# Both mixers: gates from padded weights in one sum, and another order of work at the end

## The edit

The gate weights get a padded layout of 36 columns per 128 channels: input gates in columns 0 to 3, forget gates in columns 32 to 35, zeros between. So the input gates come out on partitions 0 to 3 and the forget gates on partitions 32 to 35 of one sum. The attention's first half is turned one step earlier. The sigmoid of the output gate is multiplied in ahead (`gated`), into its own buffer, and `close` is one product per token half; GpSimd makes the inverse norms for two heads at a time; the turned recurrence of the first half goes between the two parts of an output unit and is released in pairs.

```diff
@@ -196,8 +196,8 @@
         WR = sb("WR", [128, 13440], F32R, at=place["WK"])
         HFH = sb("HFH", [128, 22, 256], F32R, at=place["WK"])
         HFL = sb("HFL", [128, 22, 256], F32R, at=place["WK"] + 22 * 1024)
-        GWH = sb("GWH", [128, 64], F32R)
-        GWL = sb("GWL", [128, 64], F32R)
+
+        GWH, GWL = (sb(f"GW{'HL'[z]}", [128, 8, 36], F32R, at=place["WK"] + (13440 + 288 * z) * 4) for z in range(2))
         PS = ctx.enter_context(nc.psum_tensor("PS", [128, 8, 512], F32))
 
 
@@ -375,9 +375,14 @@
         mx.R2 = al(256)
         mx.YD = al(1024).rearrange("p (b n) -> p b n", b=2)
         mx.YM = mx.QK.rearrange("p c n -> p (c n)")[:, 0:1024].rearrange("p (b n) -> p b n", b=2)
+        mx.YS = mx.DQ.rearrange("p h n -> p (h n)").rearrange("p (b n) -> p b n", b=2)
 
         mx.E = [mx.G4[:, 0:384], mx.G4[:, 512:896]]
         mx.SSD, mx.RSD, mx.SSM, mx.RSM = (SM[:, 80 + 8 * z:88 + 8 * z] for z in range(4))
+
+        def gate_weights(l, z):
+
+            return ve(f"gw{l}").rearrange("p (c z n) -> p c z n", c=8, z=2)[:, :, z, :]
 
         def unit_part(u, z):
 
@@ -536,15 +541,19 @@
                 po.tensor_tensor(SM[:, 2 + b:3 + b], part, MH[:, 0:1], ALU.pow).then_inc(s_rs, 1)
             for b in range(2):
                 inverse_rms(SM[:, 12 + b:13 + b], SM[:, b:b + 1], 1024, (s_sq, squared(4, b)), 1.0, s_frs)
+
+            po.wait_ge(s_x, 8)
+            for v in (GWH, GWL):
+                po.memset(v[:, :, :].bitcast(F32), 0.0).then_inc(s_mh, 1)
             for j, stage in enumerate(SECOND):
                 if stage[:3] == "mix":
                     l = int(stage[3])
                     for z in range(2):
                         inverse_rms(mx.RSD[:, 4 * z:4 * z + 4], mx.SSD[:, 4 * z:4 * z + 4], 128, (s_ysq, 8 * l + 4 * z + 4),
                                     1.0 - lam_init(l), s_yrs)
-                    for h in range(4):
-                        inverse_rms(mx.RSM[:, 2 * h:2 * h + 2], mx.SSM[:, 2 * h:2 * h + 2], 128,
-                                    (s_nsq, 8 * l + 2 * h + 2), 1.0, s_nrs)
+                    for z in range(2):
+                        inverse_rms(mx.RSM[:, 4 * z:4 * z + 4], mx.SSM[:, 4 * z:4 * z + 4], 128,
+                                    (s_nsq, 8 * l + 4 * z + 4), 1.0, s_nrs)
                 for b in range(2):
                     inverse_rms_of_halves(SM[:, 6 + b:7 + b], (SM[:, 4 + b:5 + b], SM[:, 26 + b:27 + b]),
                                           post_place(stage)[2] ** -2.0, (s_psq, 4 * j + 2 * b + 2), s_prs)
@@ -1151,12 +1160,9 @@
                 pe_rows(pe, stage, b)
 
             def gates():
-                pe.wait_ge(s_gwl, l + 1)
-                for z in range(2):
-                    for c in range(8):
-                        o = 8 * c + 4 * z
-                        t = three(pe, pair(PS[0:4, 4, z * 256:z * 256 + 256]), (GWH[:, o:o + 4], GWL[:, o:o + 4]), both(c),
-                                  c == 0, c == 7)
+                pe.wait_ge(s_gwl, 2 * l + 2)
+                for c in range(8):
+                    t = three(pe, pair(PS[0:36, 4, 0:256]), (GWH[:, c, :], GWL[:, c, :]), both(c), c == 0, c == 7)
                 t.then_inc(s_gp, 1)
 
             def head(i):
@@ -1289,11 +1295,13 @@
 
             def turn_recurrence(b):
 
-                pe.wait_ge(s_ymn, 8 * l + 4 * b + 4)
-                pe.wait_ge(s_mem, 4 * l + 4)
+                pe.wait_ge(s_ymn, 2 * l + b + 1)
+                pe.wait_ge(*((s_ym, 4 * l + 4) if b else (s_mem, 4 * l + 4)))
                 for i in range(4):
-                    t = pe.transpose(PS[:, 6 + b, i * 128:i * 128 + 128], mx.YM[:, b, i * 128:i * 128 + 128], ident)
-                t.then_inc(s_yt, 1)
+                    t = pe.transpose(PS[:, 6 - 2 * b + i // 2, (i % 2) * 128:(i % 2) * 128 + 128],
+                                     mx.YM[:, b, i * 128:i * 128 + 128], ident)
+                    if i % 2:
+                        t.then_inc(s_yt, 1)
 
             def out(k, b, done=None, before=None):
 
@@ -1351,18 +1359,17 @@
             gate_rows(1, 0)
             decays(1)
             sums(0)
+            turn_attention(0)
             gate_rows(1, 1)
             decays(2)
             sums(1)
-            turn_attention(0)
             turn_attention(1)
             decays(3)
             out(0, 0)
             sums(2)
             sums(3)
             out(1, 0)
-            out(0, 1, s_unit)
-            turn_recurrence(0)
+            out(0, 1, s_unit, lambda: turn_recurrence(0))
             turn_recurrence(1)
             out(2, 0)
             out(3, 0, s_half)
@@ -1789,7 +1796,7 @@
                                (s_ysq, 8 * l + 2 * h + b + 1))
 
                 def attention_turned(z):
-                    ac.wait_ge(s_yt, 4 * l + z + 1)
+                    ac.wait_ge(s_yt, 6 * l + z + 1)
 
                     ac.wait_ge(s_unit, u0 + 11)
                     for i in range(2):
@@ -1798,9 +1805,10 @@
                                       scale=ve(f"yg{l}")[:, c:c + 1]).then_inc(s_oh, 1)
 
                 def recurrence_turned(b):
-                    ac.wait_ge(s_yt, 4 * l + 3 + b)
                     for i in range(4):
-                        ac.activation(HTH[:, b, 4 + i, :], PS[:, 6 + b, i * 128:i * 128 + 128], ACT.Copy,
+                        if i % 2 == 0:
+                            ac.wait_ge(s_yt, 6 * l + 2 + 2 * b + i // 2 + 1)
+                        ac.activation(HTH[:, b, 4 + i, :], PS[:, 6 - 2 * b + i // 2, (i % 2) * 128:(i % 2) * 128 + 128], ACT.Copy,
                                       scale=ve(f"yg{l}")[:, 4 + i:5 + i]).then_inc(s_oh, 1)
 
                 def decays(h):
@@ -1813,7 +1821,9 @@
                         square(mx.YM[:, b, h * 128:h * 128 + 128], mx.SSM[:, 2 * h + b:2 * h + b + 1],
                                (s_nsq, 8 * l + 2 * h + b + 1))
 
-                ac.activation(GWH[:, :], ve(f"gw{l}"), ACT.Copy).then_inc(s_gwh, 1)
+                ac.wait_ge(s_mh, 3)
+                for z in range(2):
+                    ac.activation(GWH[:, :, 32 * z:32 * z + 4], gate_weights(l, z), ACT.Copy).then_inc(s_gwh, 1)
                 for b in range(2):
                     ac.wait_ge(*((s_unit, u0 + 2) if b else (s_r0, 2 * j + 1)))
                     ac.activation(mx.DV[:, b, :], PS[:, 2 * b, :], ACT.Copy).then_inc(s_dv, 1)
@@ -1858,8 +1868,8 @@
                 column(1)
                 outs(1)
                 column(2)
+                weights(2)
                 scores(3)
-                weights(2)
                 probs(3)
                 column(3)
                 outs(2)
@@ -1874,11 +1884,11 @@
                 hi(u0 + 13)
                 decays(1)
                 sums(0)
-                hi(u0 + 14)
+                attention_turned(0)
                 decays(2)
-                attention_turned(0)
                 attention_turned(1)
                 sums(1)
+                hi(u0 + 14)
                 decays(3)
                 ac.wait_ge(s_unit, u0 + 12)
                 for b in range(2):
@@ -2426,8 +2436,10 @@
                 cos, sin, r4 = cs("cos"), cs("sin"), slice(0, 4)
                 dv.memset(mx.QK[:, :, 0:3], 0.0).then_inc(own.up(), 1)
                 dv.memset(mx.MV[:, :, :, 128:129], 1.0).then_inc(s_mv1, 1)
-                dv.wait_ge(s_gwh, l + 1)
-                dv.tensor_tensor(GWL[:, :], ve(f"gw{l}"), GWH[:, :].bitcast(F32), ALU.subtract).then_inc(s_gwl, 1)
+                dv.wait_ge(s_gwh, 2 * l + 2)
+                for z in range(2):
+                    dv.tensor_tensor(GWL[:, :, 32 * z:32 * z + 4], gate_weights(l, z),
+                                     GWH[:, :, 32 * z:32 * z + 4].bitcast(F32), ALU.subtract).then_inc(s_gwl, 1)
 
                 def rotate(i):
                     dst = (mx.DK if i % 2 else mx.DQ)[:, i // 2, :]
@@ -2496,9 +2508,9 @@
                                                 ALU.subtract).then_inc(s_ol, 1)
 
                 def recurrence_turned(b):
-                    dv.wait_ge(s_oh, 8 + 12 * l + 4 * b + 8)
                     for i in range(4):
-                        dv.scalar_tensor_tensor(HTL[:, b, 4 + i, :], PS[:, 6 + b, i * 128:i * 128 + 128],
+                        dv.wait_ge(s_oh, 8 + 12 * l + 4 + 4 * b + (i | 1) + 1)
+                        dv.scalar_tensor_tensor(HTL[:, b, 4 + i, :], PS[:, 6 - 2 * b + i // 2, (i % 2) * 128:(i % 2) * 128 + 128],
                                                 ve(f"yg{l}")[:, 4 + i:5 + i], HTH[:, b, 4 + i, :].bitcast(F32), ALU.mult,
                                                 ALU.subtract).then_inc(s_ol, 1)
 
@@ -2525,25 +2537,31 @@
                     o = PS[:, 4 + h % 2, 0:258].rearrange("p (b n) -> p b n", b=2)
                     dn = SM[:, 64 + 2 * h:66 + 2 * h]
                     dv.wait_ge(s_ms, 4 * l + h + 1)
-                    dv.tensor_scalar(dn, o[:, :, 128], -1.0, None, ALU.mult).then_inc(own.up(), 1)
```

(33 more changed lines are left out.)

## The program it belongs to

```python
def _mlstm(qk, v, o, gates, conv_w, conv_b, gate_b, norm_g):
    ...
    g = (gates + gate_b).reshape(B, NC, CHUNK, 2, ML_HEADS).transpose(3, 0, 4, 1, 2)
    log_i = g[0]
    log_f = jax.nn.log_sigmoid(g[1])
    ...
    h = num / jnp.maximum(jnp.abs(den), jnp.exp(-m))[..., None]
    h = h.transpose(0, 2, 3, 1, 4).reshape(B, S, ML_HEADS, ML_V_DIM)
    h = _rmsnorm(h, norm_g).reshape(B, S, ML_WIDTH)
    return jax.nn.sigmoid(o) * h

def _mixer(h, w_in, w_out, lam_vecs, subln_g, lam_init, conv_w, conv_b, gate_b, ml_norm_g):
    proj = (h @ w_in).astype(jnp.float32)
    da_q, da_k, da_v, ml_qk, ml_v, ml_o, ml_g = jnp.split(proj, SPLIT_IDX, axis=-1)
    y_da = _diff_attention(da_q, da_k, da_v, lam_vecs, subln_g, lam_init)
    y_ml = _mlstm(ml_qk, ml_v, ml_o, ml_g, conv_w, conv_b, gate_b, ml_norm_g)
    y = jnp.concatenate([y_da, y_ml], axis=-1).astype(h.dtype)
    return y @ w_out
```

## Baseline

| what | value |
|---|---|
| median of three runs | 2088.09 us |
| profiled execution | 2086.97 us, span 2085.2 us, mean granted clock 0.984 |
| PE busy | 1946.6 us (93%) |
| VectorE busy | 877.5 us (42%) |
| ScalarE busy | 671.0 us (32%) |
| GpSimd busy | 62.9 us (3%) |
| first mixer, 1288.40 to 1302.00 us | PE busy 13.60, VectorE 6.52, ScalarE 6.46 |
| first mixer, 1302.00 to 1322.00 us | PE busy 20.00, VectorE 16.78, ScalarE 11.85 |
| first mixer, 1322.00 to 1352.00 us | PE busy 29.32, VectorE 25.29, ScalarE 22.52 |
| first mixer, 1352.00 to 1372.00 us | PE busy 18.73, VectorE 15.74, ScalarE 11.33 |
| first mixer, 1372.00 to 1384.00 us | PE busy 10.94, VectorE 10.07, ScalarE 8.32 |

### Its profile

The page is one execution under the profiler, slowest core; times in us unless marked ns, Lnnn a source line. Parts: engine busy times, 40 slices in busy tenths (PEclk is TensorE's granted clock), DMA queues, the critical chain, the costliest instruction groups (busy, mean ns, idle before and its releaser), DMA issues. The chain is left out here.

```text
span 2085.2 us, 36442 instructions
## 1 busy us (share of the span) xinstructions
PE 1946.6 (93%) x16108; PEld 1376.0 (66%) x16108; DVE 877.5 (42%) x1407; ACT 671.0 (32%) x1136; POOL 62.9 (3%) x103
## 2 busy tenths in 40 slices
PE   6998899887989999898879999999999999999998
PEld 6444344445875444444458888878888888877887
DVE  4011111104651111111146665876665665786663
ACT  2000000003430000000044556665555554566552
POOL 0000000000000000000020000010000000011000
PEclk9999999999999999999999999999999999999999
DMA  9999999997569999999965554336555555324551
GB/s 382 425 427 426 427 426 427 426 427 323 225 242 399 426 427 426 427 426 427 426 283 219 197 182 175 129 111 224 190 182 185 205 189 182 142 105 189 185 198 62
DMA packets 57339, 599.41 MB, mean 287 GB/s; under 512 B 6608, under 2 KB 7120, under 8 KB 10320
## 3 DMA queue, kind: packets, MB, share of 16 engines
q1 hardware_dynamic: 56016, 593.52, 70.6%
q10 hardware_dynamic: 1152, 3.41, 0.5%
HBM read 595.86 MB, written 1.05 MB: 286 GB/s over the span
## 5 line engine op out<-in xcount | busy, mean ns | idle before, releaser
L1921 DVE TENSOR_TENSOR SPLIT<-RING,SPLIT 128x2048 fp32r<-128x2048 f32 (+2 forms) x178 | 398.8, 2255 | 141.3 <-ACT SPLIT L1402 141.1
L705 PE MATMUL PS<-RING,WK 128*32 128x512 f32 x800 | 362.7, 607 | 48.8 <-DMA RING<-in_w_down 27.2
L1071 PE MATMUL PS<-HTB,SPLIT 128*128 128x512 f32 x1152 | 402.8, 396 | 0.0
L1402 ACT ACTIVATE SPLIT<-RING 128x2048 fp32r<-128x2048 f32 (+2 forms) x178 | 332.7, 1887 | 44.1 <-DMA RING<-in_units 44.1
L1072 PE MATMUL PS<-HTB,SPLIT 128*128 128x256 f32 x1152 | 320.4, 278 | 0.0
L705 PEld LDWEIGHTS PS<-RING,WK 128*32 128x32 f32 x800 | 85.6, 112 | 289.2 <-issue 255.7
L1071 PEld LDWEIGHTS PS<-HTB,SPLIT 128*128 128x128 f32 x1152 | 216.2, 188 | 50.9
L1548 ACT ACTIVATE WK<-PS 128x128 f32<-128x128 f32 x64 | 17.7, 277 | 718.4 <-PE PS L675 718.4
L1072 PEld LDWEIGHTS PS<-HTB,SPLIT 128*128 128x128 f32 x1152 | 216.7, 188 | 0.2
L675 PE MATMUL PS<-RING,WK 128*32 128x128 f32 x6272 | 203.5, 275 | 11.9 <-issue 11.0
L675 PEld LDWEIGHTS PS<-RING,WK 128*32 128x32 f32 x6272 | 178.0, 110 | 35.8 <-issue 31.9
(11 more groups left out here) (327 smaller groups left out, 2304.1 us busy)
## 6 DMA issues: line engine op xcount, KB each, us to landing
RING<-in_units SPq DMA_DIRECT2D x171, 1024.0 KB, 4.8
RING<-in_w_up SPq DMA_DIRECT2D x54, 2048.0 KB, 37.5
RING<-in_w_down SPq DMA_DIRECT2D x52, 2048.0 KB, 34.7
RING<-in_w_gate SPq DMA_DIRECT2D x44, 2048.0 KB, 34.6
WK<-in_w_gate SPq DMA_DIRECT2D x20, 2048.0 KB, 36.6
WK<-in_w_up SPq DMA_DIRECT2D x10, 2048.0 KB, 40.3
WK<-in_w_down SPq DMA_DIRECT2D x10, 2048.0 KB, 33.1
RING<-in_units SPq DMA_DIRECT2D x4, 768.0 KB, 15.9
```

The costliest lines, as they stand in the source:

```text
L705: t = pe.matmul(PS[32 * i:32 * i + 32, 4 + h, :], mo.HE[:, pb, 32 * f:32 * f + 32], v[:, c, 512 * h:512 * h + 512], start=f == 0, stop=f == 3)
L1071: pe.matmul(out.rearrange("p (z b n) -> p z b n", z=2, b=2), wh, HTB[:, :, :, c, :], start=start, stop=False)
L1402: ac.activation(unit_part(u, 0), loaded(u), ACT.Copy).then_inc(s_hi, 1)
L1921: dv.tensor_tensor(unit_part(u, 1), loaded(u), unit_part(u, 0).bitcast(F32), ALU.subtract).then_inc(s_lo, 1)
```

## A guess before measuring

The prediction took PE, through the number of products it issues and its few waits, to bound both mixers: 5.6 us (gates) + 2.0 us (order) = 7.6 us, from 2088.1 to 2080.5 us, range 2077.5 to 2083.5 us.

## On the chip

About level: a run takes 0.4% less time than it did.

The kernel after takes 2079.59 us as the median of seven runs (2077.41 to 2081.19), beside 2087.33 us for the kernel before in the same comparison (2083.74 to 2090.83). The ratio is 0.996, with a 95% interval of 0.995 to 0.9969. That is 7.7 us less by the medians; 2080.5 us had been forecast.

A forecast was written before the change was run, and what follows sets the result against it.

The forecast's parts named there:

- main term: Gates of both mixers: padded columns halve the 96 products; 24 x 0.117 = 2.8 us per mixer, 5.6 us in all.
- second term: End of each mixer: the new order keeps about 1.0 of 1.2 us per mixer, 2.0 us in all.
- It does not come back as waiting: After the gates: VectorE stood 9.3 us in two waits for these products, so it starts gate work earlier by the same amount.
- the 1.2 us that PE waits for the turned attention: Before the output product: with the first pair turned one block earlier, nearly all of this 1.2 us wait goes.
- The recurrence's end: Closing (2.19 us) shortens by one wide product per row half; PE still waits for squares and power; no separate size.
- the other side: Moved split and gating products delay closing over 3 us per mixer beyond gate savings: about 2089.5 us; chances 0.10 within 0.2%, 0.03 slower.

## Looking back

### Why the prediction was right, and which step of it missed

The main cause is the number of products that PE issues for the gates. The kernel before with the padded gate sum alone is 5.42 us shorter from the first gate product to the end of the span (791.33 against 796.75 us), of 7.58 us for the whole change; its timed ratio is 0.9969 (0.9959 to 0.9979). The prediction held in its time and in its main term. Its second term, 1.0 us per mixer for the new order of work, came out in size by luck: about half of it came from a step that was not in the sum.

- **Products follow each other every 0.117 us, and 24 go in each mixer: 2.8 us, 5.6 us in all.** Right. The head products start 2.79 us after the first gate product instead of 5.57 us. With the padded sum of the kernel after made twice, the 48 products took 5.60 us again, and the kernel was 5.65 us longer. The record of 0.28 us per product would have given 24 x 0.28 = 6.7 us per mixer; the distance between starts was the number to use.
- **It does not come back as waiting, because VectorE was idle there.** Right. With the padded sum alone, PE's waits at the mixer's end were 1.23, 0.39 and 0.66 us, as before, and the 2.7 us were still there at the next stage. VectorE, which had waited 9.3 us for the gate products of both mixers, began its closing work 2.7 us earlier.
- **Nearly all of the 1.2 us that PE waits for the turned attention goes, as its first half is turned one step earlier.** Wrong in size. From the fourth decay product (a decay product opens the work of each of the four recurrent heads on PE) to the first output unit it is 2.57 us instead of 3.10 us, 0.53 us less. Waits of 0.4 and 0.3 us stand in its place, as the second half is still turned late and goes through ScalarE and VectorE, and PE now arrives at the last decay product before VectorE has used the bank. The 0.53 us hold also what shorter sums on VectorE give, 0.18 us by the kernel that keeps the old ones; no run moved the attention's first half alone.
- **The recurrence's end brings a little.** Nearly nothing: with the gates and the attention's order made, but the old end kept, the first mixer took 96.81 us, against 96.53 us with the new end, and 0.18 us of the 0.28 us were there before that end. Closing, which multiplies in the inverse norms, fell from 2.19 to 1.29 us, but the first transposes are asked for half an output unit earlier, while a gating product of 0.69 us on VectorE ahead of the last sums and a wider power on GpSimd (1.01 us for four columns, 0.69 to 0.70 us for two) stand in the same chain. PE waits once for 1.74 us instead of in several places.
- **The order brings about 1.0 us per mixer in all.** Right as a sum, by luck: with the order alone it was 1.07 us in the first mixer and 0.90 us in the second. But half of it comes from a step that the forecast put at nothing by not naming it. ScalarE's eviction of the third head's turned weights went ahead of four exponentials. That took 0.87 us from the way to the first decay product, and 0.3 to 0.36 us of it went again in a wait for the silu behind it. Of the 1.06 us by which the first mixer is shorter beyond the 2.78 us of the gates, 0.51 us are there at the second decay product by this step, 0.53 us come ahead of the first output unit, and 0.02 us behind it. With ScalarE's swap made alone, the second mixer was 0.45 us shorter, and the first was 0.51 us ahead where its granted clock fell to half. This step made up for what the attention's wait did not give; without it the order is worth some 0.55 us per mixer, and the forecast would have been about 1 us too low, still inside its range. The wait was in the profile before, as 0.63 us on PE ahead of the third head's output product.
- **The range and the other side.** The chain over the split that was moved on ScalarE and the gating products on VectorE could have cost more than the gates save. It did not: the third output unit starts 3.6 us earlier than before, and its split is in time. The price of this way did not follow from its words: a chain over 3 us later in each mixer beyond what the gates save gives 2094 us or more from 2088.1, and not 2089.5.

The interval of the ratio, 6.5 to 10.4 us of 2087.33, is 3.9 us wide, and the time ahead of the mixers varies by more than that: over seven profiles the first gate product starts from 1282.87 to 1290.00 us. The 7.58 us from the first gate product on, from one profile of each kernel, is the firmer measure, and the 7.6 us forecast are met there.

### What to carry to other kernels

Price a removed matmul by the distance between starts at the same clock, not by its recorded duration; weight columns up to 36 were free here, so two small products with the same moving operand are better made as one with padded weights. If the engine that consumes them is idle then, its whole list moves earlier and the gain reaches the end. In a list that is worked off in order, look for evictions that PE waits for and that stand behind work with more slack: one swap gave about 0.5 us per mixer here, the rebuilt end of the recurrence 0.2 to 0.3 us.

### What the runs showed of the hardware that was not expected

**A half clock that cost nothing.** In the kernel after, the granted clock fell in the second mixer, in the stretch around the first output unit. The second line is that stretch (stretch, its length, busy time of PE, PEld, DVE, ACT and POOL, granted clock, DMA share, GB/s):

```profile
1845.00:1852.50 7.50, 7.50 (x44) 6.07 (x42) 6.89 (x18) 2.59 (x8) 0.00 (x0) 1.00 0.22 79
1852.50:1859.10 6.60, 5.87 (x20) 4.52 (x20) 5.66 (x14) 6.11 (x11) 1.20 (x2) 0.74 0.18 72
1859.10:1865.00 5.90, 5.90 (x33) 4.85 (x31) 4.06 (x12) 3.42 (x9) 1.20 (x2) 1.00 0.00 0
```

Products start 0.43 us apart there instead of 0.23 us. Just before, PE had waited 0.28 and 0.44 us and done small products of four rows. PE comes to the turned recurrence 1.57 us later than in the first mixer, counted from the first gate product, and its wait there is 0.26 us instead of 1.74 us:

```profile
1865.38 0.63 PE L1301 MATMUL PS<-CS,WK 128*128 128x128 f32 x4 [0.26 <-issue]
```

The transposes start after 81.79 us, against 81.70 us, so the mixers are nearly equally long (96.62 and 96.53 us): what VectorE, ScalarE and GpSimd do sets this point, and PE has over 1.5 us to spare. The kernel with the new order but the old gates, and the one with the padded sum made twice, had the same fall in the same place (0.74 both times); the profile before and the two kernels that keep the old end of the recurrence with the padded gates had none there. In the kernel before with only ScalarE's eviction moved, the clock was half for about 6 us in the first mixer, at the end of a wait of 1.23 us, and that mixer was 2.6 us longer than the second (102.50 and 99.88 us). At that old end PE waited only 1.06 us in all in the kernel before, which leaves less slack to take up such a loss. Whether the new order brings the fall on, or each is chance, stays open with one profile of each kernel.

**Weight loads.** A load of 36 columns is recorded as 111 ns, one of 4 columns as 83 to 84 ns, one of 128 columns as 188 ns. They overlap the products, and the distance between products was the same with 4 and with 36. The Trainium skill, page "TensorE: Matmul & The Clock Gate", section "LDWEIGHTS (loading the stationary operand)", gives the number of columns divided by 1.2 as the time in ns, an estimate of 27 ns between 4 and 36 columns; the measured difference is 27 ns. A whole load is recorded some 80 ns longer than this formula makes it (111 ns against 30 ns for 36 columns), and here the measurement decides.

**What a wait costs.** In the kernel before, the wait ahead of the third head's output product is recorded as 0.63 us, but the product starts 0.91 us after the one before, where 0.12 us is usual: 0.79 us lost. The record of the product before reaches 0.16 us into the gap. Removing this wait took 0.87 us from the way to the first decay product.
